# First block: the third query unit a step sooner, the compressed keys' unit, rotation, shift and inner layer a step later

**Trace summary.** One profiled execution on the slowest core, in us unless ns is written; L12 is line 12 of the kernel. 1 busy time (PEld: TensorE's weight loads), 2 busy tenths in 40 slices (PEclk: granted clock), 3 DMA queues, 4 the chain that ended last, 5 costly groups with the idle time before them and its releaser, 6 DMA issues.

```text
span 1573.5 us, 28753 instructions
## 1 busy us (share of the span) xinstructions
PE 1487.4 (95%) x11878; PEld 1442.8 (92%) x11878; DVE 1085.6 (69%) x1915; ACT 781.6 (50%) x1364; POOL 59.5 (4%) x61
## 2 busy tenths in 40 slices
PE   5899799999989799999899988999989999899999
PEld 5888799999888699999899988999989999899999
DVE  8666678888757578888885466666458745766653
ACT  6544467534534367733545544544435554454442
POOL 0000000000000000000030030000000201200000
PEclk9999799999999799999899999999999999999999
DMA  8224268998323148899444433555534444445452
GB/s 321 81 82 161 81 215 332 326 347 321 119 108 135 54 148 332 320 352 337 171 158 143 170 147 134 188 188 184 186 134 167 161 145 152 161 149 185 179 187 79
DMA packets 42433, 296.51 MB, mean 188 GB/s; under 512 B 5056, under 2 KB 5312, under 8 KB 6848
## 3 DMA queue, kind: packets, MB, share of 16 engines
q1 hardware_dynamic: 41888, 294.66, 51.0%
q10 hardware_dynamic: 416, 0.02, 0.0%
HBM read 293.61 MB, written 1.05 MB: 187 GB/s over the span
## 4 chain that ended last, share of the span: by engine, by line
PE 74%; DVE 13%; DMA 5%; ACT 4%; issue 2%; POOL 1%; SPq 0%; DVEq 0%; ACTq 0%
PE acc L760 22%; PE acc L761 21%; PE acc L762 21%; DVE wL L1611 5%; DMA ring<-stream 5%; ACT wH L1278 2%; DVE ring L1601 1%; PE ps_t L872 1%; PE acc L931 1%; PE acc L841 1%; PE ps_s L859 1%; PE ps_s L857 1%; PE acc L939 1%; PE ps_o L882 1%; PE ps_o L881 1%
## 5 line engine op out<-in xcount | busy, mean ns | idle before, releaser
L1611 DVE TENSOR_TENSOR wL<-ring,wH 128x1024 fp32r<-128x1024 f32 x444 | 549.0, 1243 | 299.2 <-ACT wH L1278 294.2
L760 PE MATMUL acc<-hH,wH 128*128 128x256 f32 x2240 | 653.1, 292 | 37.6 <-DVE wL L1611 16.3
L761 PE MATMUL acc<-hL,wH 128*128 128x256 f32 x2240 | 638.7, 285 | 0.0
L762 PE MATMUL acc<-hH,wL 128*128 128x256 f32 x2240 | 638.5, 285 | 0.0
L1278 ACT ACTIVATE wH<-ring 128x1024 fp32r<-128x1024 f32 x444 | 462.0, 1050 | 253.1 <-DMA ring<-stream 130.0
L760 PEld LDWEIGHTS acc<-hH,wH 128*128 128x128 f32 x2240 | 434.9, 194 | 47.9 <-issue 24.6
L761 PEld LDWEIGHTS acc<-hL,wH 128*128 128x128 f32 x2240 | 435.0, 194 | 3.6 <-issue 2.9
L762 PEld LDWEIGHTS acc<-hH,wL 128*128 128x128 f32 x2240 | 434.6, 194 | 0.0
L760 PE MATMUL acc<-aH,wH 128*128 128x256 f32 x864 | 245.0, 284 | 1.4 <-DVE wL L1611 1.4
L761 PE MATMUL acc<-aL,wH 128*128 128x256 f32 x864 | 244.5, 283 | 0.0
L762 PE MATMUL acc<-aH,wL 128*128 128x256 f32 x864 | 244.5, 283 | 0.0
(11 more groups left out here) (304 smaller groups left out, 1692.1 us busy)
## 6 DMA issues: line engine op xcount, KB each, us to landing
ring<-stream SPq DMA_DIRECT2D x276, 1024.0 KB, 4.9
cst<-consts SPq DMA_DIRECT2D x1, 1347.0 KB, 15.5
x<-xin SPq DMA_DIRECT2D x4, 256.0 KB, 4.1
out<-x SPq DMA_DIRECT2D x4, 256.0 KB, 4.1
onc<-once SPq DMA_DIRECT2D x1, 516.0 KB, 16.1
v1all<-vec SPq DMA_DIRECT2D x1, 355.0 KB, 9.2
v2all<-vec SPq DMA_DIRECT2D x1, 330.0 KB, 16.6
nv<-pos SPq DMA_DIRECT2D x1, 256.0 KB, 4.1
```

The lines of the kernel that those rows point to most:

```text
L760: pe.matmul(out, w[0], y[0], start=first, stop=False)
L761: pe.matmul(out, w[0], y[1], start=False, stop=False)
L762: return pe.matmul(out, w[1], y[0], start=False, stop=last)
L1611: TTN(wL[:, n % SPLIT, :], ring[:, g % RING, half * UNIT:(half + 1) * UNIT], wH[:, n % SPLIT, :].bitcast(F32), ALU.subtract).then_inc(lo_r ...
```

**Old kernel.**

- time, median of 3 runs: 1583.04 us (1581.09 to 1586.06)
- profiled execution's own time: 1575.29 us
- span of its profile: 1573.5 us
- TensorE matmul busy: 1487.4 us (95%)
- VectorE busy: 1085.6 us (69%)
- ScalarE busy: 781.6 us (50%)
- chain that ended last: TensorE 74%, VectorE 13%, DMA 5%, ScalarE 4%

**Reference program.**

```python
proj = rms_norm(x, ln1_gain[l]) @ w_in[l]
(nsa_q, k_cmp, v_cmp, k_slc, v_slc, k_win, v_win, nsa_gate,
 mla_cq, mla_ckv, mla_kpe, ret_q, ret_k, ret_v, ret_gate) = jnp.split(proj, offsets, axis=-1)
# nsa: six heads (three query units of two heads each) over selected, windowed and compressed keys
q  = partial_rope(nsa_q)
kc = gelu(blocks(partial_rope(k_cmp) + pos_k) @ w1_k) @ w2_k      # compressed keys: rotation, shift, inner layer
vc = gelu(blocks(v_cmp + pos_v) @ w1_v) @ w2_v
...
x = x + concat(o_nsa, o_mla, o_ret) @ w_out[l]
x = x + square(relu(rms_norm(x, ln2_gain[l]) @ w_up[l])) @ w_down[l]
```

**Change tried.** The third query unit `q2` and the compressed keys' unit `kc` change places in the order of units, in the weight tile that they share, and in the slots: `q2` is projected in slot 2 and rotated in slot 3, `kc` is projected in slot 3 and rotated in slot 4, with its shift directly behind the rotation, and the inner layer `hidk` moves from the end of slot 4 to the end of slot 5. All work stays the same in kind and size.

```diff
-UNITS1 = ["cq0", "cq1", "ckv", "q0", "ks", "q1", "kc", "q2", "kw", "vc", "kpe", "rqa", "rka", "rqb", "rkb", "r4"]
+UNITS1 = ["cq0", "cq1", "ckv", "q0", "ks", "q1", "q2", "kc", "kw", "vc", "kpe", "rqa", "rka", "rqb", "rkb", "r4"]
...
-FILL1 = ["tm10", "tm11", "kc", "q2", "kw", "vc", "kpe", "rqa", "rka", "rqb", "rkb", "r4", "tm20", "tm21", "tm30", "tm31"]
+FILL1 = ["tm10", "tm11", "q2", "kc", "kw", "vc", "kpe", "rqa", "rka", "rqb", "rkb", "r4", "tm20", "tm21", "tm30", "tm31"]
 SLOTS1 = NH1 + 2
-MID1 = {3: ["kc"], 4: ["q2"], 5: ["kw"], 7: ["kpe"], 8: ["rqa"], 9: ["rka", "mq0"], 10: ["rqb", "mq1"],
+MID1 = {3: ["q2"], 4: ["kc"], 5: ["kw"], 7: ["kpe"], 8: ["rqa"], 9: ["rka", "mq0"], 10: ["rqb", "mq1"],
         11: ["rkb", "mq2"], 12: ["r4", "mq3"], 13: ["mq4"]}
 ROPES1 = ["q0", "ks", "q1"] + [u for i in range(SLOTS1) for u in MID1.get(i, [])]
-END1 = {4: ["hidk"], 6: ["mk0", "mk1", "mk2"], 7: ["hidv", "mk3", "mk4"], 8: ["mv0", "mv1", "mq0"], 9: ["mq1", "mq2"],
+END1 = {5: ["hidk"], 6: ["mk0", "mk1", "mk2"], 7: ["hidv", "mk3", "mk4"], 8: ["mv0", "mv1", "mq0"], 9: ["mq1", "mq2"],
```

**Forecast.** The prediction took the ring slot freed by the inner layer's product as the bound: 5.1 us of later transfer plus 1.4 us of lowered clock, 6.5 us in sum, gave 1589.5 us, range 1585.0 to 1594.0 us.

**After the run.** The edit cost 0.65% of the run time.

The changed kernel takes 1593.9 us (median of 10 runs, 1589.25 to 1599.12), the kernel before 1583.45 us (10 runs beside it). The ratio is 1.0065, with a 95% interval of 1.0044 to 1.0085: slower, by some 10.4 us. The experiments further down are set against 31 other runs of the kernel before (median 1583.5 us), of which one of 3672.05 us counts as a slow run and is left out of the ratios.

The account below looks back on a forecast made before the run.

Parts of the forecast that it names:

- The step on the ring slot: Behind the inner layer's product, both layers: 6.96 us transfer, rounding, maxima, then head 6's scores; 10.4 and 10.3 us.
- The step on the removed and added waits: Ahead of head 4's scores, waits of 2.43 and 1.10 us vanish; a 4.29 us slot delays transfer, 5.1 us together.
- The term for the clock: Behind TensorE's idle time ahead of head 6's scores: an estimated 1.4 us for more work at a lowered clock.
- The way to the other side: Slack behind the load absorbs the shift; only removed waits of 2.43 and 1.10 us count, 1579.5 us; faster by over 0.3%: 0.05.

**Why the prediction was right about the direction and short on the size.**

The forecast was 1589.5 us, slower by 6.5 us, in a range of 1585.0 to 1594.0 us; the kernel took 1593.9 us, slower by 10.4 us. That lies inside the range by 0.1 us, which is luck: the interval of the measured ratio, 1.0044 to 1.0085, is much wider than that. The stretches below are read from two profiled executions of each kernel, called the first and the second pair of traces.

**Main cause.** The compressed keys' inner layer was moved behind slot 5. Its product is the last reader of a weight tile, and two tiles of the stream can only be loaded once that tile's ring slot is free; ScalarE and VectorE stop in front of the second of them, and with them the scores that TensorE needs next. Moving this product alone, with everything else left in its old place, made the kernel slower by 0.78% (0.47% to 1.09%), and putting it alone back in the changed kernel gave 0.997 of the time before (0.9944 to 0.9997). Of the loss, in the mean of the two pairs of traces, 4.3 us are later scores of head 6, which come behind the later load, and 6.5 us are slower work right behind these scores, which starts at the lower clock after the longer wait.

**The step on the ring slot held.** The prediction read from the chain of waits that 7 us of transfer, the rounding and the scores follow the product in fixed order. In the changed kernel the chain has the same links, a transfer of 6.97 us, and 10.4 us from the product's end to the scores. Loading the awaited tile first of the two brought those scores 2.5 us sooner in layer 0 and the time to 1.0015 of before (0.9989 to 1.0041), with the product as late as ever.

**The step on the removed and added waits held.** It said that a slot of 4.29 us goes ahead of the product and waits of 2.43 and 1.10 us for the third query unit vanish, so that the load starts 1.9 us later in layer 0 and 3.2 us later in layer 1, 5.1 us together. In the first pair of traces the load started 2.2 and 3.1 us later, counted from the scores of slot 2, and the way from these to the scores of slot 6 grew by 2.2 and 3.3 us, 5.4 us together. In the mean of both pairs it is 4.3 us: in its second trace the kernel before lost 3.4 us there in layer 0, as the inner layer's product itself ran at the lower clock.

**The term for the clock was mis-sized.** The prediction expected TensorE's idle time to grow to about 7 us in each layer (6.07 and 7.46 us measured, 5.68 and 7.39 us in the second trace) and added 1.4 us for a lowered clock behind it. What followed was larger: in layer 0 of the first trace the granted clock was 0.50, the 1.2 GHz level, from 84 us, within the wait, to 93 us, and 0.57 on average from 99 to 107 us. The way from the scores of slot 6 to those of slot 8 took 21.1 to 22.3 us in all four layers traced, against 17.0, 17.6, 18.5 and 20.6 us before: 6.5 us more for both layers together in the mean. The 1.4 us had only three transposes at the lower clock to go by (0.77 against 0.48 us), while whole projections ran at it. By the Trainium skill, "TensorE: Matmul & The Clock Gate", section "HAM oscillation — how this bites in real kernels", a wait for a transfer lets the gate fall back, and the work behind it starts at the lower rate; the trace agrees, with 6.07 us of waiting and then 0.50. Behind all eight traced waits of 4.95 to 7.46 us ahead of head 6's scores (two traces of the changed kernel, one with the inner layer alone moved, one with the awaited tile loaded first) the first scores took 0.75 or 0.80 us; behind all traced waits of 1.50 to 3.08 us ahead of them they took 0.49 us. Filling the wait with matmuls of no use kept the clock at 1.00 in layer 1, where slots 6 to 8 then took 16.7 us instead of 21.3, and brought the whole time to 1586.99 us, 1.0025 of before (1.0002 to 1.0049). In layer 0, where 1.9 us of the wait were left, the clock fell in spite of the filling, so the term is not sized exactly by that run.

**The way to the other side did not come.** The prediction's counter-case was that slack behind the load absorbs the shift and only the removed waits count, at 1579.5 us. From slot 8 to the closing projection's output both kernels took the same time within 0.1 us in the mean, so nothing was given back. That the removed waits are worth something is borne out by the run with the inner layer back in its old slot, though barely clear of the noise: 1579.29 us, 0.997 of before (0.9944 to 0.9997).

**What stays open.** The clock's share varies between executions of one and the same kernel. The two traces of the kernel before differ by 9.7 us in these slots (252.0 and 261.7 us), and so one pair of traces gave 14.6 us and the other 7.1 us for a measured difference of 10.4 us. That the mean of the two comes so near is in part luck, and the split into 4.3 and 6.5 us is no more than an estimate. The Trainium skill, "TensorE: Matmul & The Clock Gate", section "What's actually happening", says that the number of matmuls at the lower rate varies from run to run of one kernel; the traces agree, as the inner layer's 32 matmuls in layer 0 took 3.71 us in one execution of the kernel before and 6.98 us in the other. Why the clock falls in one execution and not in the other was not settled.

**What to carry to other kernels.**

Ask of every operation that is moved later what its end sets free: here a product of 3.7 us held the ring slot for a transfer that the rest of the slot's work used to cover, and the wait that the move saved was the smaller part. Where an idle time of some microseconds opens ahead of TensorE, as here with 5 to 7.5 us, price what follows at the lower clock over the whole stretch of work behind it, from rows at that level, and not over the one group that shows it. A single pair of traces can show the mechanism and still be off in size by several microseconds; a second trace of the kernel before tells how far.

**What was not expected of the hardware.**

The clock also fell where TensorE was not idle: the product of the inner layer, 32 matmuls of 30 columns, took 3.71 us in the first trace of the kernel before, 5.25 us with the inner layer put back, and 6.98 us in the second trace of the kernel before, where the granted clock was 0.53 from 70 to 80 us. In the first trace of the kernel before the clock fell too, to 0.57 from 75 to 79 us, but only behind that product, in work after which TensorE waited another 1.61 us for the load. In the first trace of the kernel after, the clock fell a second time, to 0.57 from 99 to 107 us, while TensorE was busy all the time, around the second such product, that of the compressed values.
